# Reordering the start of a streaming-encoder kernel, and three weight splits, on one Trainium2 core

**Trace summary.** One profiled execution on the slowest core, in us unless ns is written; L12 is line 12 of the kernel. 1 busy time (PEld: TensorE's weight loads), 2 busy tenths in 40 slices (PEclk: granted clock), 3 DMA queues, 4 the chain that ended last, 5 costly groups with the idle time before them and its releaser, 6 DMA issues.

```text
span 1619.6 us, 22107 instructions
## 1 busy us (share of the span) xinstructions
PE 1525.6 (94%) x7941; PEld 1264.6 (78%) x7941; DVE 1073.6 (66%) x1032; ACT 881.6 (54%) x978; POOL 150.4 (9%) x163
## 2 busy tenths in 40 slices
PE   4998999889999999999899999999999999999996
PEld 3997556689999974568688888888888888888884
DVE  3566523454454424655548988888888888888884
ACT  2555103453333232434447777777777777777773
POOL 2012101121000011001031010000001000000100
PEclk8999999989999999999889999999999999999998
DMA  8342323249953450401079999999999999999991
GB/s 274 105 156 86 110 85 134 59 125 301 278 145 115 143 191 1 156 11 53 1 276 404 388 382 391 380 394 389 383 388 368 391 360 389 392 361 388 361 348 47
DMA packets 218432, 393.13 MB, mean 243 GB/s; under 512 B 11507, under 2 KB 84806, under 8 KB 218342
## 3 DMA queue, kind: packets, MB, share of 16 engines
q1 hardware_dynamic: 208646, 359.48, 61.9%
q0 software_dynamic: 9728, 32.91, 6.7%
HBM read 367.38 MB, written 26.28 MB: 243 GB/s over the span
## 4 chain that ended last, share of the span: by engine, by line
PE 75%; DMA 4%; DVE 4%; ACT 3%; issue 2%; SPq 0%; DVEq 0%; POOL 0%; POOLq 0%; ACTq 0%
PE bank L1437 27%; PE bank L1455 14%; PE bank L944 5%; PE bank L1211 5%; PE bank L1232 5%; PE bank L1047 4%; DMA view<-in_ffn_w 3%; PE bank L1245 3%; PE bank L1441 3%; PE bank L929 2%; PE bank L920 2%; PE bank L1465 1%; DVE ffn_w L2255 1%; ACT part L1911 1%; PE bank L1295 1%
## 5 line engine op out<-in xcount | busy, mean ns | idle before, releaser
L2569 DVE TENSOR_TENSOR part<-view,part 128x2048 fp32r<-128x2048 f32 x264 | 604.4, 2291 | 87.5 <-ACT part L1911 87.0
L1911 ACT ACTIVATE part<-view 128x2048 fp32r<-128x2048 f32 x264 | 506.5, 1918 | 134.2 <-PE bank L1437 84.9
L1437 PE MATMUL bank<-part,xg 128*128 128x512 f32 x1920 | 452.6, 393 | 1.1 <-DVE view L2644 1.1
L1437 PEld LDWEIGHTS bank<-part,xg 128*128 128x128 f32 x1920 | 359.9, 189 | 75.7 <-issue 1.2
L1455 PE MATMUL bank<-part,hidT 128*128 128x512 f32 x1056 | 248.0, 390 | 6.8 <-DVE hidT L2606 6.8
L1455 PEld LDWEIGHTS bank<-part,hidT 128*128 128x128 f32 x1056 | 197.6, 188 | 49.2 <-DVE part L2569 8.1
L1211 PE MATMUL bank<-hT,ffn_w 128*128 128x320 f32 x1056 | 158.2, 311 | 8.1 <-DVE ffn_w L2255 5.5
L1211 PEld LDWEIGHTS bank<-hT,ffn_w 128*128 128x128 f32 x1056 | 156.3, 189 | 9.8 <-DVE ffn_w L2255 6.8
L944 PE MATMUL bank<-h,e_tile 128*128 128x320 f32 x576 | 91.8, 323 | 14.1 <-DVE h L2032 8.3
L944 PEld LDWEIGHTS bank<-h,e_tile 128*128 128x128 f32 x576 | 89.5, 198 | 16.3 <-issue 8.8
L2255 DVE TENSOR_TENSOR ffn_w<-view,ffn_w 128x2048 fp32r<-128x2048 f32 x22 | 50.4, 2292 | 51.3 <-ACT ffn_w L1757 51.3
(11 more groups left out here) (300 smaller groups left out, 1615.2 us busy)
## 6 DMA issues: line engine op xcount, KB each, us to landing
view<-in_moe_w SPq DMA_DIRECT2D x528, 512.0 KB, 8.8
view<-in_ffn_w SPq DMA_DIRECT2D x44, 512.0 KB, 6.5
slots<-view POOLq DMA_DIRECT2D x5, 2560.0 KB, 14.7
view<-in_even_w_in SPq DMA_DIRECT2D x6, 2048.0 KB, 15.6
view<-in_ffn_w SPq DMA_DIRECT2D x8, 1408.0 KB, 6.2
view<-in_attn_w_in SPq DMA_DIRECT2D x3, 2048.0 KB, 9.2
view<-in_xattn_w_k SPq DMA_DIRECT2D x2, 2048.0 KB, 9.6
view<-in_xattn_w_v SPq DMA_DIRECT2D x2, 2048.0 KB, 8.9
```

The lines of the kernel that those rows point to most:

```text
L1437: ins = mm(H[g][w], xg[x][:, at], part[u % 3][r][:, (2 * c + w) * 512:(2 * c + w + 1) * 512], start=begin and n == 0, stop=done and n == 2)
L1911: A(part[u % 3][0], RAW[u % DEEP], ACT.Copy).then_inc(sg("split_hi"), 1)
L2569: V.tensor_tensor(part[u % 3][1], RAW[u % DEEP], part[u % 3][0].bitcast(F32), ALU.subtract).then_inc(sg("split_lo"), 1)
```

**Old kernel.**

| what | us |
| --- | --- |
| median of 3 runs (lowest to highest) | 1626.84 (1623.3 to 1631.96) |
| profiled execution, own time | 1621.28 |
| profiled execution, span | 1619.6 |
| TensorE matmul busy | 1525.6 (94% of the span) |
| VectorE busy | 1073.6 (66%) |
| ScalarE busy | 881.6 (54%) |

**Task.**

```python
def rms_norm(x, g):
    return x * lax.rsqrt(jnp.mean(x * x, axis=-1, keepdims=True) + EPS) * g

def even_mixer(h, S0, w_in, w_out, w_s, b_s, ln_g, ln_b, lb, out_g):
    u, v, q, f, i, g = jnp.split(h @ w_in, EVEN_SPLITS, axis=-1)     # w_in: 1024 x 3072
    a_out, v_rows = gmlp_spatial_gate(u, v, w_s, b_s, ln_g, ln_b)
    o, S = hgrn2_scan(q, f, i, lb, S0)                               # chunked gated linear recurrence
    b_out = rms_norm(o, out_g) * jax.nn.silu(g)
    return jnp.concatenate([a_out, b_out], axis=-1) @ w_out, v_rows, S

# layer 0: x += even_mixer(rms_norm(x)); x += cross_attn(rms_norm(x)); x += swiglu(rms_norm(x))
# layer 1: x += swa(rms_norm(x)) @ w_out; x += cross_attn(rms_norm(x)); x += moe_swiglu(rms_norm(x))
def cross_attn(h, mk, mv, w_q, w_o, q_g):
    q = rms_norm((h @ w_q).reshape(B, L, X_HEADS, X_HDIM), q_g)
    ...
```

**Patch.** At the start, the first 2 MB unit (f) is issued behind x and ahead of the nine parameter loads; the parameters are turned after x, but ahead of the matmuls of the first norm. GpSimd issues the small inputs, the caches and the state only when the first norm's sums are finished. In the even layer, tile 22 is split ahead of the last scan level's differences and exponential, tile 23 ahead of the four gelus of u on ScalarE. In the odd layer, tile 40 goes into a buffer of the AO tiles and is split ahead of the last residual. No arithmetic is added or taken away.

```diff
@@ -371,10 +371,10 @@
             for b in range(3):
                 plan(("hnat", b, c // 4), 2 + b)
 
-    plan("prm", "misc")
     for b in range(3):
         for k in range(2):
             plan(("xin", b, k), "misc")
+    plan("prm", "misc")
     plan_norm(0)
     for w in "fqig":
         for h in range(4):
@@ -594,7 +594,7 @@
 
     def tile_parts(t):
 
-        return (e_tiles if t < XQ[0] else ao_tiles if AO <= t < AO + 8 else x_tiles)[t % 2]
+        return (e_tiles if t < XQ[0] else ao_tiles if AO <= t <= XQ[1] else x_tiles)[t % 2]
 
     def tile_views(t, eng):
 
@@ -613,19 +613,19 @@
             sp.dma_start(xin[0:n, b], src).then_inc(sg("x_loaded"), 16)
 
 
+        def load_unit(n):
+            name = UNITS[n]
+            k = 4 if name[:2] == "xo" else KC
+            sp.dma_start(split(RING[unit_slot(n)], k), unit_source(name)).then_inc(sg(f"ring_full{unit_slot(n)}"), 16)
+
+        load_unit(0)
         rows = lambda x: x.rearrange("l (k p) -> (l k) p", p=P)
         for at, src in ((R_MIX, rows(a["norm_mix"])), (R_XAT, rows(a["norm_xattn"])), (R_FFN, rows(a["norm_ffn"])),
                         (R_MEM, rows(a["xattn_mem_norm"])), (R_LB0, rows(a["hgrn_lb_logits"])),
                         (R_LNG, a["gmlp_ln_g"][0]), (R_LNB, a["gmlp_ln_b"][0]), (R_OUT, a["hgrn_out_norm"]),
                         (R_XQ, a["xattn_q_norm"])):
             sp.dma_start(prow[at:at + src.shape[0], :], src).then_inc(sg("prm_loaded"), 16)
-
-        def load_unit(n):
-            name = UNITS[n]
-            k = 4 if name[:2] == "xo" else KC
-            sp.dma_start(split(RING[unit_slot(n)], k), unit_source(name)).then_inc(sg(f"ring_full{unit_slot(n)}"), 16)
-
-        for n in range(FIRST):
+        for n in range(1, FIRST):
             if n >= 3:
                 full(sp, LAST_USE[UNITS[n - 3]])
             if n >= 3 and UNITS[n - 3] == "u":
@@ -717,6 +717,11 @@
         pool.memset(ones_d, 1.0 / D).then_inc(sg("const_set"), 1)
         pool.memset(ones_h, 1.0 / P).then_inc(sg("const_set"), 1)
         pool.memset(eps, EPS).then_inc(sg("const_set"), 1)
+        pool.wait_ge(bank_full[use[("norm", 0)][0]], use[("norm", 0)][1] + 1)
+        pool.memset(X[0], 1.0).then_inc(sg("scan_ones"), 1)
+        pool.wait_ge(sg("scan_ones"), 1)
+        pool.memset(X[0].rearrange("p (c t) -> p c t", t=CH)[:, :, 0:1], 0.0).then_inc(sg("scan_mask"), 1)
+
         pool.dma_start(kg, a["xattn_k_norm"].partition_broadcast(P)).then_inc(sg("small_loaded"), 16)
         pool.dma_start(qkg[:, 0], a["attn_q_norm"][0].partition_broadcast(P)).then_inc(sg("small_loaded"), 16)
         pool.dma_start(qkg[:, 1], a["attn_k_norm"][0].partition_broadcast(P)).then_inc(sg("small_loaded"), 16)
@@ -733,11 +738,6 @@
                 .then_inc(sg("cache_loaded"), 16)
         pool.dma_start(bsr, a["gmlp_b_s"].rearrange("o g t -> (o g t)").partition_broadcast(P)).then_inc(sg("bs_loaded"), 16)
         pool.dma_start(Ss, a["state_hgrn"][0, 0].rearrange("h k v -> k h v")).then_inc(sg("state_loaded"), 16)
-
-        pool.wait_ge(bank_full[use[("norm", 0)][0]], use[("norm", 0)][1] + 1)
-        pool.memset(X[0], 1.0).then_inc(sg("scan_ones"), 1)
-        pool.wait_ge(sg("scan_ones"), 1)
-        pool.memset(X[0].rearrange("p (c t) -> p c t", t=CH)[:, :, 0:1], 0.0).then_inc(sg("scan_mask"), 1)
 
         def level_keys(n):
             b = LEVELS[n]
@@ -975,12 +975,12 @@
 
 
         pe.wait_ge(sg("const_loaded"), 16)
-        pe.wait_ge(sg("prm_loaded"), 16 * 9)
-        transposes("prm", [(0, prow[0:NROW, :])])
         for b, (t0, n) in enumerate(BLOCKS):
             pe.wait_ge(sg("x_loaded"), 48)
             for k in range(2):
                 transposes(("xin", b, k), [(i * P, xin[0:n, b, (4 * k + i) * P:(4 * k + i + 1) * P]) for i in range(4)])
+        pe.wait_ge(sg("prm_loaded"), 16 * 9)
+        transposes("prm", [(0, prow[0:NROW, :])])
         pe.wait_ge(sg("const_set"), 5)
         norm(0)
 
@@ -1507,7 +1507,7 @@
         def tile_high(t):
 
             raw, parts = tile_views(t, act)
-            if t == XQ[1]:
+            if t == XQ[1] + 1:
                 full(act, TILES[AO + 7][2])
             elif t not in (0, 1, XQ[0], XQ[0] + 1, AO, AO + 1):
                 full(act, TILES[t - 2][2])
@@ -1615,11 +1615,12 @@
             tile_high(18 + h)
             out = full(act, ("v", h))
             A(head(vT, h), out[:, 0:T], ACT.Gelu_apprx_tanh).then_inc(freed(("v", h)), 1)
-        for n in range(3, 6):
-            level(n)
+        level(3)
+        level(4)
+        tile_high(22)
+        level(5)
+        tile_high(23)
         for h in range(4):
-            if h < 2:
-                tile_high(22 + h)
             out = full(act, ("u", h))
             A(head(uT, h), out[:, 0:T], ACT.Gelu_apprx_tanh).then_inc(freed(("u", h)), 1)
         logs()
@@ -1896,8 +1897,7 @@
             swa_tail(i, *GROUPS[i])
             tile_high(AO + i - 8)
             window_high(*GROUPS[i])
-        squares(4, tiles={c: AO + c + 2 for c in range(6)})
-        tile_high(XQ[1])
+        squares(4, tiles={c: AO + c + 2 for c in range(6)} | {7: XQ[1]})
         tile_high(XQ[1] + 1)
         xattn(1)
         squares(5, tiles={1: XO[1] + 2, 3: XO[1] + 3})
@@ -2049,14 +2049,14 @@
             out = full(dve, key)
             V.tensor_tensor(xT[:, m], xT[:, m], out[:, 0:T], ALU.add).then_inc(freed(key), 1)
 
-        out = full(dve, "prm")
-        V.tensor_copy(prm[:, 0:NROW], out[:, 0:NROW]).then_inc(freed("prm"), 1)
-        dve.wait_ge(freed("prm"), 1)
         for b, (t0, n) in enumerate(BLOCKS):
             for k in range(2):
                 key = ("xin", b, k)
                 out = full(dve, key)
                 V.tensor_copy(xT[:, 4 * k:4 * k + 4, t0:t0 + n], split(out, 4)[:, :, 0:n]).then_inc(freed(key), 1)
+        out = full(dve, "prm")
+        V.tensor_copy(prm[:, 0:NROW], out[:, 0:NROW]).then_inc(freed("prm"), 1)
+        read(dve, "prm")
         tile_low(0)
         norm(0)
         tile_low(1)
@@ -2135,8 +2135,9 @@
         tile_low(21)
         for n in range(3):
             level_scores(n)
+            if n == 2:
+                tile_low(22)
             level_pre(n + 3)
-        tile_low(22)
         level_query(3)
         tile_low(23)
         level_query(4)
@@ -2515,12 +2516,13 @@
             window_low(i, *GROUPS[i])
         tile_low(AO + 1)
         for m in range(KC):
+            if m == 7:
+                tile_low(XQ[1])
             residual(("ao", m), m)
             if m < 6:
                 tile_low(AO + m + 2)
             read(dve, ("ao", m))
             gained_low(4, m)
-        tile_low(XQ[1])
         tile_low(XQ[1] + 1)
         xattn(1)
 
```

**Effect.** Change in run time: -1.4%.

The kernel after took 1599.95 us (median of 4 runs, 1597.48 to 1606.04), beside 1625.07 us before (median of 4 runs, 1619.98 to 1631.96). The ratio is 0.9862, with a 95% interval of 0.9825 to 0.9899: faster by 1.4%, more than forecast. The profiled execution after took 1606.04 us, the slowest of its four, with a span of 1604.3; the profiled one of before took 1621.28.

What follows compares the result with a forecast made beforehand. The prediction took TensorE, busy for 94% of the span, to bound the kernel. Its terms summed as 7 + 3 + 5 - 1 = 14 us, giving 1613 us, between 1607 and 1620 in 8 of 10 cases.

Steps and rivals of the forecast that it cites:

- the start: Ahead of the first product: sums end near 22 to 23 us, first product starts near 26, 7 us gained before restart.
- XQ: At the change from AO: the 3.81 us wait goes almost wholly, with about 1.5 us of slow clock; 5 us gained.
- the tiles of u: At the u products: tile 22 comes in time, about 2 to 3 us of wait move to tile 23; 3 us gained.
- the gains hold to the end: Behind each of the three places TensorE still sets the pace, so the summed 14 us lasts to the kernel's end.
- slow restart: At the first product: the clock's restart may take 1 us of the 7 us gained there.
- three causes together: At the kernel's start: x turned first, caches out of the way, first weight unit ahead of parameters; together 7 us gained.
- the way to the other side: Strongest counter-case: parameters, queued behind 2 MB, land at 29.11 us; first product near 37, later gains used up; 1631 us.

**Why the prediction was right in kind and too small.**

The main cause of the gain is that three waits of TensorE shrink. Ahead of the first product it waited 8.30 us for f, the first weight unit, to land and be split; now it waits 3.04 us, and the product starts at 25.5 us on average instead of 32.9. Ahead of the third product of u the wait was 3.80 us; one of 1.47 us, ahead of the fourth, is left. Between the attention's output weights (AO) and the query weights of the cross-attention (XQ) 3.81 us became 0.32. With the last two went the slow clock behind them. Starts in the timelines of eight traces (two of the whole change, one of before, five of kernels with parts of it) give each its size, as the mean with that part less the mean without it, in us:

| stretch | without that part | with it | gain | forecast |
| --- | --- | --- | --- | --- |
| span's start to first product (whole start) | 33.13, 32.97, 32.49 | 27.34, 23.33, 25.75 | 7.4 | 7 - 1 |
| start of u to the mean's matmuls | 20.92, 19.77, 19.77 | 15.91, 15.90, 15.88, 15.91, 15.90 | 4.3 | 3 |
| start of AO to the end of the XQ products | 49.87, 49.22, 50.01 | 43.45, 43.46, 44.95, 45.00, 45.01 | 5.3 | 5 |

Together 17.0 us. (The two traces with another start than before or after are left out of the first row. The gain there is the least certain: the three traces with the new start spread over 4 us.) Each part alone made the kernel faster as well: 1614.51 us with the start alone, 1615.94 with the tiles of u alone, 1616.33 with tile 40 alone, against 1621.67 before (29 runs) and 1600.66 for the whole.

- That the three waits fall and that the gains hold to the end was right: each part alone shortened the whole by 5.3 to 7.2 us. From the first product to the scan the trace repeats to 0.05 us (80.09 to 80.14 us in all eight), so nothing is given back there.
- The forecast of 1613 us missed by 12.3 us the 1600.66 that the kernel after took in a second, larger set of runs. 5.2 of these are the starting point: 14 us were taken from the median of the first 3 runs (1626.84), and 29 runs of the same kernel have their median at 1621.67. The other 7.1 are the gain: 14 forecast, 21.0 measured. (In the first set, four runs of each kernel, it was 25.1: 1625.07 to 1599.95.)
- The step that failed is the size of two terms of the sum, the start and the tiles of u; with XQ's 0.3 us they make 3 of the 7. The start was put at 7 less 1 for a slow restart and is worth 7.4. The first product came at 25.5 on average, as forecast (26), but the restart cost nothing new; before, the first product restarted just as slowly (its first 24 matmuls and the wait behind them fill 6.9 us in both). At u, 3 us were counted because a wait of 2 to 3 us was expected for tile 23. The wait is 1.47 us, and the clock stays at 1.00 behind it, so the gain is 4.3 (5.0 against the one trace that the forecast was read from, in which the slow clock cost 2.7 us; in the two other traces with the old order it cost 1.5). At XQ 5 were forecast and 5.3 measured.
- 4.0 us (21.0 less 17.0) are left that no stretch accounts for. The interval of the ratio in that larger set (0.9822 to 0.9891) puts the gain at 17.7 to 28.9 us of 1621.67, so the three stretches reach just below its lower end. Part of the 4 us may be the AO products. They took 28.27 us in all three traces with the whole new start (two of the whole change, one of the start alone) and 29.67 to 29.82 in the five others, though nothing in them was changed. Whether that is the new start's doing or chance is not shown: the kernel with only the caches moved reached AO at the same 708.92 us as the first trace of the whole change and took 29.82. The other stretches that stood out in that trace did not repeat in the second one (48 gather matmuls ahead of the experts: 13.3 us, then 8.5, as before the change). The two traces of the whole change cannot settle the rest, as each is the slowest execution of its set (1606.04 and 1607.85 us) and lost time where nothing was changed, 4.8 us at the gather in one and 7.2 in the up-projection of the dense layer in the other. How often such losses fell in the runs that were only timed is not known, so what the 4 us are stays open.
- The mechanism at the start was told as three causes together (x turned first, unit f ahead of the parameters, the caches out of the way). The runs (one of each, with its trace) showed that one carries it. With only the caches, state and small inputs moved behind the first norm, the first product starts at 25.05 us. With the new order of f and the parameters, but the caches issued at once, it starts at 38.46: just the way to the other side that the prediction named (parameters at 29, first product near 37). So the new order beside GpSimd's early loads costs 5.3 us, and with these out of the way it buys nothing measurable (25.05 us without it; 23.33, 25.75 and 27.34 with it). What delayed f is that GpSimd's 2.9 MB (3.46 MB on its queue at the start, less 0.61 MB of constants) were under way at the same time on the same transfer engines: with the order of the change, the three units landed a median of 23.4 us after issue with them and 13.5 without. The Trainium skill, page "DMA: Bandwidth & Descriptors", section "Issuing engines are not separate DMA queues", says that transfers issued by SyncE, ScalarE and GpSimd run on the same 16 engines and interleave; these two times agree.
- The bytes are not all of that delay of f. Moved ahead of f, 2.9 MB are about 7.4 us at the 385 GB/s that the traces show (an estimate), while f landed 22.9 us after issue before and 8.5 with GpSimd's loads moved, 14.4 sooner. About 4 us of the rest fit the hole from 9 to 13 us, in which the engines carried 1 to 41 GB/s while 36 KB of sinks and router weights were loading. No run moved these small loads without the caches, so how the delay splits between them is an estimate, not shown.

**What to carry to other kernels.**

Ask of every early transfer when its data is first used: 2.9 MB, most of them first used some 158 us into the span, cost some 7 us at the start, because they were under way on the same engines as the first weights. Moving a load up its own queue did not help here while another queue competed with it (38.46 us to the first product instead of 33.13). Look at small loads too: while 36 KB of them were under way, almost nothing moved for 4 us. Price a wait of TensorE with the slow clock behind it, and look how long the wait is that is left: here 1.47 us kept the clock and 3.80 us did not, so that shortening the wait was nearly as good as removing it. A base of 3 runs with a spread of 9 us is itself uncertain by several us; a forecast's range has to hold that too.

**What was not expected of the hardware.**

The up-projection of the dense layer came in two lengths in eight traces, whatever part of the change was in: 162.9 to 164.8 us in five, 170.0 to 170.8 in three. In one of the long ones TensorE's waits for split weights there (who waited for what, us, times, longest) were:

```profile
PE bank L1211 <- DVE ffn_w L2256: 11.2, 5, 4.8
```

against 5.5 before:

```profile
PE bank L1211 <- DVE ffn_w L2255: 5.5, 5, 1.6
```

So 5.7 of the 7.2 us between these two traces (170.8 and 163.6) are such waits; what made them longer is not shown. The gather ahead of the experts took 8.5 us in seven traces and 13.3 in one, with the same wait of 0.97 us ahead of it as in a second trace of the same kernel, where it took 8.5. The 16 records of the first norm's sums took 4.5 to 7.1 us. Single traces of this kernel therefore differ by several us in places that a change does not touch, and a part's worth has to be read in its own stretch.
